# The setup stage of a fused two-block transformer kernel: the filters' middle product, the features' transfer, the first modulation dots and the low features in other places

## The diff under test

Four edits. The middle product runs ahead of the first filter tile, into banks 0 and 1 in place of 6 and 7, so it no longer waits until the decay product has read those. The transfers of `feat` and `fw1` are issued before the constants, with a semaphore of their own, and TensorE waits for the constants and the other weights only ahead of the second layer. The low part of the features' second half is planned at 30.3 in place of 32.4. The first 16 modulation dots are planned at 51, 55, ..., 71 and then at 93, 96.8, ..., 127.2, in place of 29, 35.3, ..., 123.5.

```diff
@@ ada_plan
-    q = [(0, 8 * (j % 2) + j // 2, FILTERS + 6 + 6.3 * j) for j in range(16)]
+    q = [(0, 8 * (j % 2) + j // 2, FILTERS + (28 + 4 * j if j < 6 else 70 + 3.8 * (j - 6))) for j in range(16)]
@@ setup_sp
+            sp.dma_start(m.feat[:, :], D["feat"]).then_inc(*FE_FIRST.next(0, by=16))
+            sp.dma_start(m.fw1[:, :], D["fw1"]).then_inc(*FE_FIRST.next(0, by=16))
             for dst, name in ((vecs, "vecs"), (ident, "ident"), (ones, "ones"), (m.onesbd, "onesbd"),
                               (m.rotm, "rotm"), (m.negm, "negm")):
                 sp.dma_start(dst[:, :], D[name]).then_inc(*CONST.next(0, by=16))
-            sp.dma_start(m.feat[:, :], D["feat"]).then_inc(*FE_IN.next(0, by=16))
-            sp.dma_start(m.fw1[:, :], D["fw1"]).then_inc(*FE_IN.next(0, by=16))
@@ setup_dve
-            yield 32.4
+            yield FILTERS + 7.3
             feature_low(dve, 1)
@@ setup_pe
-            pe.wait_ge(*CONST[0])
-            pe.wait_ge(*FE_IN[0])
+            pe.wait_ge(*FE_FIRST[0])
...
             yield 13.0
+            pe.wait_ge(*CONST[0])
+            pe.wait_ge(*FE_IN[0])
             pe.wait_ge(*FE_ACT[0])
@@ filters_pe
+                if cs == 0 and nt == 0:
+
+                    pe.wait_ge(*W4_IN[0])
+                    pe.wait_ge(*FE_ACT[2, 0])
+                    for o in range(2):
+                        pe.matmul(PS[0:1, o, :], m.h3[R64, 0:1], m.w4[R64, o, 0, :], start=True,
+                                  stop=True).then_inc(*FI_PE.next("middle", o))
...
-                if cs == 0 and nt == 0:
-
-                    for o in range(2):
-                        pe.wait_ge(*FI_DVE["both", o])
-                        pe.matmul(PS[0:1, 6 + o, :], m.h3[R64, 0:1], m.w4[R64, o, 0, :], start=True,
-                                  stop=True).then_inc(*FI_PE.next("middle", o))
@@ filters_dve
                 if nt + cs == 0:
+                    yield FILTERS + 7.5
                     for o in range(2):
                         dve.wait_ge(*FI_PE["middle", o])
                         dve.wait_ge(*FI_DVE["both", o])
-                        dve.tensor_tensor(m.ft[0:1, o, :], PS[0:1, 6 + o, :], m.dec[0:1, 0, :],
+                        dve.tensor_tensor(m.ft[0:1, o, :], PS[0:1, o, :], m.dec[0:1, 0, :],
                                           ALU.mult).then_inc(*FI_DVE.next("middle", o))
```

More of the change, by code:

```diff
@@ L459, in build @@
         X_SAVED = signal("x_saved")
-        FE_IN, FE_PE, FE_DVE, FE_ACT = signal("feat_loaded"), signal("feat_pe"), signal("feat_dve"), signal("feat_act")
+        FE_IN, FE_FIRST, FE_PE, FE_DVE, FE_ACT = signal("feature_weights_loaded"), signal("feat_loaded"), signal("feat_pe"), signal("feat_dve"), signal("feat_act")
         FE_POOL = signal("feat_pool")
```

## What the kernel has to compute

```python
h = sin(freq * (features(L) @ w1 + b1))     # features: (L, 33), width 64
h = sin(freq * (h @ w2 + b2))
h = sin(freq * (h @ w3 + b3))
h = h @ w4                                  # (L, 2 orders x 2 directions x 512)
filters = h.reshape(L, 2, 2, 512) * decay   # decay = exp(-t * |deltas|)
circ = concat([h_fwd, zeros(1), h_bwd[:0:-1]])   # then its spectrum

mod = silu(c) @ w_ada[l] + b_ada[l]         # six parts of 1024: shift, scale, gate, twice
h = rms_norm(x) * (1 + scale) + shift       # first block, layer 0
```

## The kernel as it stood

| what | value |
|---|---|
| time, median of 3 runs | 4261.57 us (4260.4 to 4269.15) |
| profiled execution, its own time | 4263.63 us |
| its span | 4261.8 us |
| PE busy in the span | 4111.9 us (96%) |
| DVE busy in the span | 2182.2 us (51%) |
| PE busy, granted clock in 30 to 35 us | 1.72 us of 5, 0.80 |
| in 35 to 40 us | 3.38 us of 5, 0.50 |
| in 60 to 80 us | 16.17 us of 20, 0.91 |
| in 80 to 100, 100 to 120, 120 to 140 us | all of each stretch, 1.00 |
| VectorE busy in 40 to 50, 50 to 60, 100 to 120 us | 9.58, 9.90 of 10; 19.08 of 20 |

### One profiled run, no edit

The page is one execution under the profiler, slowest core; times in us unless marked ns, Lnnn a source line. Parts: engine busy times, 40 slices in busy tenths (PEclk is TensorE's granted clock), DMA queues, the critical chain, the costliest instruction groups (busy, mean ns, idle before and its releaser), DMA issues. The chain is left out here.

```text
span 4261.8 us, 47241 instructions
## 1 busy us (share of the span) xinstructions
PE 4111.9 (96%) x18882; PEld 3121.9 (73%) x18882; DVE 2182.2 (51%) x3323; ACT 1454.2 (34%) x2365; POOL 100.0 (2%) x154
## 2 busy tenths in 40 slices
PE   8999999999999999999999999989999999999997
PEld 5777655788888877655688888867777777887785
DVE  7776555634343365455633333363454463546656
ACT  4433544312122233445321121233434343324433
POOL 2100000000000000000000000000000000000000
PEclk8999999999999999999999999999999999999998
DMA  6533200233331110200122222121111111116541
GB/s 235 178 98 119 74 6 20 65 96 98 95 98 55 55 65 30 87 15 16 30 74 66 73 74 59 46 83 46 45 43 43 45 45 57 47 52 215 182 169 55
DMA packets 93858, 325.32 MB, mean 76 GB/s; under 512 B 10376, under 2 KB 11432, under 8 KB 92490
## 3 DMA queue, kind: packets, MB, share of 16 engines
q1 hardware_dynamic: 75066, 250.48, 18.0%
q0 software_dynamic: 18576, 71.84, 5.4%
HBM read 287.67 MB, written 34.60 MB: 76 GB/s over the span
## 5 line engine op out<-in xcount | busy, mean ns | idle before, releaser
L1088 PE MATMUL PS<-hi,WH 128*128 128x512 f32 x1440 | 568.2, 395 | 29.9 <-issue 13.4
L1088 PE MATMUL PS<-hi,WL 128*128 128x512 f32 x1440 | 567.7, 394 | 0.0
L1088 PE MATMUL PS<-lo,WH 128*128 128x512 f32 x1440 | 564.4, 392 | 0.0
L564 ACT ACTIVATE WH<-raw 128x1024 fp32r<-128x1024 f32 x304 | 319.7, 1052 | 677.5 <-PE PS L1088 504.9
L1070 PE MATMUL PS<-hi,WH 128*128 128x512 f32 x1248 | 527.4, 423 | 1.1 <-ACT vf L1166 1.1
L1070 PE MATMUL PS<-hi,WL 128*128 128x512 f32 x1248 | 493.9, 396 | 0.0
L1070 PE MATMUL PS<-lo,WH 128*128 128x512 f32 x1248 | 491.7, 394 | 0.0
L574 DVE TENSOR_TENSOR WL<-raw,WH 128x1024 fp32r<-128x1024 f32 x264 | 323.0, 1223 | 149.2 <-ACT WH L564 149.1
L1088 PE MATMUL PS<-ah,WL 128*128 128x512 f32 x1008 | 395.6, 392 | 0.0
L1088 PE MATMUL PS<-ah,WH 128*128 128x512 f32 x1008 | 394.9, 392 | 0.0
L1088 PE MATMUL PS<-al,WH 128*128 128x512 f32 x1008 | 393.3, 390 | 0.0
(11 more groups left out here) (453 smaller groups left out, 6428.7 us busy)
## 6 DMA issues: line engine op xcount, KB each, us to landing
adab<-in_w_ada POOLq DMA_DIRECT2D x120, 512.0 KB, 4.6
raw<-in_win SPq DMA_DIRECT2D x104, 512.0 KB, 3.6
raw<-in_up SPq DMA_DIRECT2D x64, 512.0 KB, 3.6
raw<-in_down SPq DMA_DIRECT2D x64, 512.0 KB, 3.6
raw<-in_dft SPq DMA_DIRECT2D x24, 512.0 KB, 4.0
sp_x<-X SPq DMA_DIRECT2D x24, 512.0 KB, 5.2
X<-sp_x SPq DMA_DIRECT2D x24, 512.0 KB, 4.2
raw<-in_wout SPq DMA_DIRECT2D x24, 512.0 KB, 3.7
```

The source lines that it names most:

```text
L564: act.activation(WH[:, j % 2, :], raw[:, j % 2, :], ACT.Copy).then_inc(*W_HI.next(j))
L1088: mm = pe.matmul(bank[b + hf], w[:, k, :], r[:, k, HALF[hf]], start=k == 0 and w is wh and r is hi, stop=k == 7 and w is wl)
```

## Measured

Change in run time: -0.15%.

| what | before | changed |
|---|---|---|
| time, median of 21 runs each | 4263.47 us (4258.40 to 4271.09) | 4255.92 us (4252.70 to 4261.54) |
| ratio, 95% interval | | 0.9985 (0.9979 to 0.9991) |
| span of the profiled execution | 4261.8 us | 4254.1 us |
| PE busy in the span | 4111.9 us | 4105.1 us |

The ratio is 6.4 us of 4263, from 4 to 9 by its interval; the two medians themselves lie 7.6 us apart. The kernel is faster, and the time lies inside the range.

What follows compares the result with a forecast made beforehand. The prediction took VectorE to limit the first 70 us, up to TensorE's last filter wait at 66.54 us. Gains of 4.8 + 1.3 + 0.5 + 1.6 = 8.2 us took 4261.6 to 4253.4 us, range 4249 to 4259 in 8 of 10 cases.

Steps and rivals of the forecast that it cites:

- TensorE works without a pause from the last wait to the first norm: From 66.5 us to the first norm TensorE never pauses on the spectra, so gains ahead should reach the end whole.
- nothing would take the gain back later: After the first filter tiles: no later loss expected; the last dot moves about 4 us but stood well ahead of the norm.
- strongest other side: Crowded dots hold VectorE on w_ada transfers, spectra sums come late, TensorE stalls at each table; 12 us lost, ending at 4266 us.
- The loss of TensorE's clock: Within that opposing case: TensorE, stalling at each table, loses its clock for a stretch; counted inside the 12 us lost.
- The first layer starts 1.3 us sooner: First layer, up to 2 us sooner as its weights' pause of 3.24 us shrinks; 1.3 us counted, limited by ScalarE's sine.
- The bound named: ScalarE's sine, idle 1.31 us before, can come at most that much sooner, as its table load stands ahead.
- 4.8 us leave VectorE's list: Before the first filter half's last low part: dots and middle product's pause leave VectorE, low features cost a little; 4.8 us together.
- 0.5 us of GpSimd's delay: GpSimd's last low part in the first filter tiles no longer runs beside a dot: 0.5 us won.
- 3.6 for three of them: The dot at 34.73 us and two more before the last low part leave VectorE's list, 1.2 us each.
- The middle product, counted at 1.7 us: VectorE's pause of 1.36 us for the middle product goes, with 0.3 us for the second order.
- The sooner low features were counted at -0.4 us: The low features' instruction is only moved; the next tile's low part then waits for ScalarE, some -0.4 us.
- 1.6 us come from the clock: TensorE regains full clock sooner and may keep it after the last pause; 1.6 of up to 2.2 us counted.

## Review

### Why the prediction was right, and which step of it missed

Forecast were 4253.4 us, that is 8.2 us of gain, in a range of 4249 to 4259. Measured were 4255.9 us and 6.4 us of gain (4 to 9 by the interval). **The main cause of the measured gain** is that VectorE, which paces the first filter tiles, has less before their last low part and starts a little sooner: TensorE's last wait for such a tile ends at 57.2 us in place of 66.5. Of these 9.3 us, 2.7 are given back by 150 us, through VectorE waiting for w_ada transfers, and at the first norm the kernel is 6.7 us ahead: 2.0 us from the sooner start (about half of it luck of the profiles) and 4.7 from the shorter list. The modulation dots, moved out of that list, are the largest part of it at 57 us (4.7 us), but they cause the give-back too, and 0.8 to 1.8 us of their gain are left at the norm. What lasts is for the most part the sooner start, the low features and the middle product (the one-row product of tap 0).

- *TensorE works without a pause from the last wait to the first norm, so what is won ahead of it reaches the end whole.* True of the kernel before, untrue of the changed one, and this is the step that failed, with its sentence that nothing would take the gain back later: a give-back put at nothing was 4.0 us. The changed kernel has two new stalls of TensorE, 1.07 us at 128.3 and 2.08 us at 141.7 us. I had looked at whether the last dot is done before the norm, not at what stands behind each dot in VectorE's list. The changed plan has the last ten dots 3.8 apart in planned time where they were 6.3 apart. There are two buffers for w_ada, so a tile's transfer has less than two such distances, while it takes 6.0 us in the median and up to 8.3 (4.8 and 7.1 before). With ten of the dots kept on VectorE and only their transfers left out, both stalls vanished and the stretch from the last wait to the norm fell from 92.8 to 88.9 us. This is the mechanism that the prediction had named as its strongest other side, at a third (4.0 us) of the 12 us that it gave to it. The loss of TensorE's clock that it had added there did not come: the granted clock stayed at 1.00 from 60 to 150 us.
- *The first layer starts 1.3 us sooner.* In the two profiles the start is 2.0 us sooner, read at the second clamp of the features' angle on VectorE (34.39 and 32.43 us). About 1 us of that is luck of the profile before: VectorE took up the first layer at 11.63 us there and at 10.67 and 10.71 us in the two other kernels with the late transfer. With the features' transfer put back alone, the clamp was 1.0 us later. Over all profiles the kernels with the early transfer reached the clamp at 31.8, 32.0, 32.1, 32.4 and 34.5 us and those with the late one at 33.4, 33.5 and 34.4: 1.2 us between the means, though the two groups overlap. The bound named, ScalarE's table load, holds for the sine: the sigmoid waits for the transfer of cond (11.2 to 12.6 us), then come 1.06 us of sigmoid, 1.28 us of table load and the sine. ScalarE sat idle 1.1 to 1.3 us before that sine in the three kernels with the late transfer and not at all in the five with the early one. The Trainium skill, "ScalarE activation tables: per-element evaluation and per-set limits", section "What a function is on this engine", gives a table load as 1283 ns; the trace agrees with 1.28 us. Behind the sine a second transfer comes into play: only in the five kernels with the early transfer does VectorE wait for the last layer's weights, 0.4 to 1.9 us (1.04 in the changed one), ahead of the second layer's angle.
- *4.8 us leave VectorE's list, and 0.5 us of GpSimd's delay.* From that clamp to the end of TensorE's last wait it was 7.4 us (32.15 to 24.79). The dots are the larger part, 4.7 us where 3.6 for three of them and 0.5 for GpSimd were counted: with the new plan of the dots alone that stretch fell by 4.7 us, and with the old plan put back alone it grew by 4.6. GpSimd's last low part, which ran beside a dot, took 1.27 us in place of 2.30, so its term was 1.0 us and not 0.5. The middle product, counted at 1.7 us, was worth 0.9 there: put back alone, VectorE waited 0.51 and 0.31 us for it, as the low features fill the rest. The sooner low features were counted at -0.4 us and brought 1.8: that is the difference between two kernels with the new dots and the old middle product, one with the low features at their old place and one with them sooner (27.44 and 25.67 us). With them sooner, VectorE's second low part no longer runs beside one of GpSimd's (0.69 us in place of 1.77), and VectorE's wait for the middle product is 0.51 us in place of 1.36.
- *1.6 us come from the clock.* This term holds. Between 40 and 50 us the granted clock was 0.94 in place of 0.50, and after the last wait no half clock follows: five steps from one pair of products to the next took 3.87 us there before (67.08 to 70.95 us) and 2.30 us in the changed kernel (57.76 to 60.06), 1.6 us less. With the transfers of ten dots left out, the whole stretch from the last wait to the norm was 1.3 us shorter than before. In the changed kernel the stalls outweigh this.

The sum as it came out, at the spare products ahead of the first norm: 2.0 (start) + 7.4 (to the last wait) - 2.7 (after it) = 6.7 us, where 1.3 + 5.3 + 1.6 = 8.2 was forecast. The terms ahead of the last wait were too small by 2.8 us together, and what lies behind it was too large by 4.3. That the sum still came near is in part luck, as the two errors cancel for the most part.

What each part is worth at the end differs from what it won at first. Counted from the clamp to the spare products ahead of the norm, the change is worth 4.7 us (122.3 to 117.6). Added one after the other, the dots' new plan brings 1.8 of them, the low features 1.1 and the middle product 1.75; with the dots put back into the whole change only 0.8 us is lost. By themselves the dots showed no change of the time (ratio 1.0001, 0.9992 to 1.0010), and with the dots back at their old plan the other parts alone measured 0.9989 (0.9980 to 0.9998), against 0.9985 for all. So time and trace both say that most of the gain lies in the other parts, though the intervals of the times overlap. The shares of those in the time can't be told apart: with the middle product back the ratio was 0.9990, with the late transfer 0.9996, each with an interval of about 4 us to either side.

### What to carry to other kernels

Work moved off a busy stretch of an in-order engine has to be followed to where it lands: what stands behind it in that engine's list there, and whether its own input can arrive in time. With two buffers the transfer has less than two distances between consumers, and the landing time to compare with is the one under the load of that stretch (here up to 8.3 us), not the median of a quiet one. And where parts of a change act on the same chain, one value per part, read from a common origin in the trace, says more than differences of a 4 ms time.

### What the runs showed of the hardware

- GpSimd's subtraction of 128 x 512 took 1.26 to 1.31 us by itself, 1.5 to 1.6 and up to 2.3 us beside VectorE's instructions with two inputs in SBUF; VectorE's own subtraction went from 0.69 to 1.78 us beside it. The Trainium skill, "SBUF — State Buffer", section "SBUF: two separate sides", says that an instruction of VectorE with two SBUF inputs and one of GpSimd that reads SBUF share a pair of ports, which the first to start holds for the whole instruction while the other one waits; the trace agrees. With the dots evenly spread, a dot of 1.22 us started 0.05 us ahead of GpSimd's last low part, which then took 2.29 us: 1.0 of the 2.64 us that TensorE waited there. The rest goes, as far as the trace tells, with the dots that VectorE took ahead of it in that stage, at 91.7 and 104.3 us, where the changed kernel had none from 84.5 to 109.2 us.
- The first transfers of an execution do not land at fixed times: in eight profiles ScalarE's first sigmoid, which waits for the 512 KB of cond, started between 11.15 and 12.61 us, and in the five kernels with the early transfer of the features the first sine followed 2.5 us behind it each time, so that the shift stays in the work that hangs on the features.
- From the first product of the first layer's input projection to the end of the span, the same instructions took 4089.4 to 4099.6 us in eight profiles. This spread of 10 us is larger than any part of the change, and the reason why the time alone could not rank the parts.
